# A decoder trunk on one core: both output projections start with four tiles that leave out the last head, and the input is turned ahead of the gate weights

### What is the reference?

```python
def trunk(x, ...):
    for i in range(DEPTH):
        h = rms_norm(x, norm_mix_g[i])
        if i % 2 == 0:
            out, C, n, m = mlstm_mixer(h, ...)   # ends: (hs * sigmoid(o)) @ w_out
        else:
            out, S = hgrn2_mixer(h, ...)         # ends: (o * silu(g)) @ w_out
        x = x + out
        x = x + swiglu_ffn(rms_norm(x, norm_ffn_g[i]), w_up[i], w_down[i])
    y = rms_norm(x, norm_final_g)
```

### What was edited?

Each output projection is cut into a first phase of ten weight tiles and a second of eight. The first four of the ten leave out the last two k blocks: they run 14, close, and are added to x. After the wait for the last head follow output tile 4 whole, a small tile that adds the two missing k blocks of output tiles 0 and 1, output tile 5, a small tile for 2 and 3, and output tiles 6 and 7. A small tile has 4 blocks and 12 matmuls. The wait for the store of the second mixer's states moves in ScalarE's order from ahead of the third tile to behind the seventh of the ten. At the start TensorE turns nine parts of the input before the first gate matmul instead of six, and the sums for the norm follow the first weight tile. The diff, cut to its core:

```diff
+class FirstTiles(Phase):
+    ORDER = (0, 1, 2, 3, 4, (0, 1), 5, (2, 3), 6, 7)
+    def __init__(self, name, base, raw_before, weights):
+        super().__init__(name, base, 1, len(self.ORDER), KT, 3, raw_before, weights, weights.rearrange("(k p) m -> p k m", p=P), None)
+    def small(self, s):
+        return isinstance(self.ORDER[s], tuple)
+    def slot(self, s):
+        return 3 if s == self.per - 1 else s % 3
+    def landed(self, it, s):
+        return self.raw_before[self.slot(s)] + (1 if s == self.per - 1 else s // 3 + 1)
+    def blocks(self, s):
+        return 4 if self.small(s) else KT - 2 if s < 4 else KT
+    def source(self, s):
+        if self.small(s):
+            return self.rows[:, KT - 2:KT, self.ORDER[s][0] * P:(self.ORDER[s][1] + 1) * P]
+        return self.rows[:, 0:self.blocks(s), self.ORDER[s] * P:(self.ORDER[s] + 1) * P]
...
+    def project(name, weights):
+        base = phases[-1].end
+        phases.append(FirstTiles(name + "_first", base, list(raw), weights))
+        for s in range(phases[-1].per):
+            raw[phases[-1].slot(s)] += 1
+        add(name, 2, 4, KT, weights, 0, [((8 + s) * P, 4 * P) for s in range(4)])
+        phases[-1].first_tile = 8
...
-    add("m_out", 4, 4, KT, w_m_out, 0, [(s * P, 4 * P) for s in range(4)])
+    project("m_out", w_m_out)
...
+        SQUARES_AT = (4, 6, 8, 11, 13, 15)
+        GATES_AT = {9: (0, 3), 10: (3, 6), 11: (6, 8), 12: (8, 10), 13: (10, 12), 14: (12, 13), 15: (13, 14), 16: (14, 15), 17: (15, 16)}
+        TILE_0_AT = {12: (0, 1), 13: (1, 3), 14: (3, 6), 15: (6, 9), 16: (9, 13), 17: (13, 16)}
...
+        def load_first(sp, ph, s):
+            sp.wait_ge(lo_done, 2 * (ph.base + s - 2))
+            shape = 2 if ph.small(s) else ph.blocks(s)
+            sp.dma_start(raw[:, ph.slot(s), 0:ph.blocks(s) * P].rearrange("p (k m) -> p k m", k=shape),
+                         ph.source(s)).then_inc(raw_landed[ph.slot(s)], 16)
...
-        def product_steps(pe, ph, s, ks, hi, lo, before_k=None):
-            out = bank[s % ph.banks][:, 0:T]
+        def product_steps(pe, ph, s, ks, hi, lo, before_k=None, b=None):
+            out = bank[s % ph.banks if b is None else b][:, 0:T]
...
-        def products(pe, ph, it, s, hi, lo, before_k=None):
+        def small_tile(pe, ph, s, outs):
+            pe.wait_ge(lo_done, 2 * (ph.base + s + 1))
+            for t, out in enumerate(outs):
+                for i in range(2):
+                    c = slice((2 * i + t) * P, (2 * i + t + 1) * P)
+                    k = KT - 2 + i
+                    pe.matmul(out, w_hi[:, s % 2, c], g_hi[:, k, :], start=(i == 0), stop=False)
+                    pe.matmul(out, w_hi[:, s % 2, c], g_lo[:, k, :], start=False, stop=False)
+                    last = pe.matmul(out, w_lo[:, s % 2, c], g_hi[:, k, :], start=False, stop=(i == 1))
+            last.then_inc(gemm_done, 1)
...
             for ph in phases:
+                if ph is M_FIRST or ph is H_FIRST:
+                    for s in range(ph.per):
+                        if ph is M_FIRST and ph.slot(s) == 3:
+                            sp.wait_ge(C_stored, MH * 32)
+                        load_first(sp, ph, s)
+                    continue
                 for s in range(ph.per):
-                    if ph is M_OUT and s == 3:
-                        sp.wait_ge(C_stored, MH * 32)
                     load_tile(sp, ph, 0, s)
                 if ph.iters > 1:
...
-                if j == 5:
+                if j == 8:
                     act.wait_ge(wg_landed, 16)
...
                 for s in range(4):
-                    if not (ph is H_OUT and s < 2):
-                        split_high(act, ph, 0, s)
-                    if s in boundary:
-                        boundary[s]()
-                    if s == 1 and ph is H_OUT:
-                        act.wait_ge(S_stored, HH * 32)
+                    split_high(act, ph, 0, s)
+                    if s == 0 and first:
+                        x_tile_act(act, r, first - 2, 0)
+                        x_tile_act(act, r, first - 1, 1)
                     if s and r is not None:
-                        x_tile_act(act, r, s - 1, (s - 1) % 2)
+                        x_tile_act(act, r, first + s - 1, (s - 1) % 2)
                     if s > 1 and r == 4:
                         keep_y(s - 2, s % 2)
                 with act.Fori(1, ph.iters) as it:
                     for s in range(4):
                         split_high(act, ph, it, s)
                         if r is not None:
-                            x_tile_act(act, r, it * 4 + s - 1, (s - 1) % 2)
...
+            def first_norms(ph, r):
+                for s in range(4, ph.per):
+                    split_high(act, ph, 0, s)
+                    if s == 6:
+                        if ph is H_FIRST:
+                            act.wait_ge(S_stored, HH * 32)
+                        x_tile_act(act, r, 0, 0)
+                        x_tile_act(act, r, 1, 1)
+                    if s == 8:
+                        x_tile_act(act, r, 2, 0)
+                        x_tile_act(act, r, 3, 1)
+                    if s == 9:
+                        x_tile_act(act, r, 4, 0)
+                        x_tile_act(act, r, 5, 1)
+            split_high(act, M_FIRST, 0, 0)
+            m6(MH - 1)
+            split_high(act, M_FIRST, 0, 1)
+            m7(MH - 1)
+            split_high(act, M_FIRST, 0, 2)
+            split_high(act, M_FIRST, 0, 3)
+            first_norms(M_FIRST, 1)
+            x_phase(M_OUT, 1)
...
             def h_end():
-                split_high(act, H_OUT, 0, 1)
+                split_high(act, H_FIRST, 0, 1)
                 h5(HH - 1)
                 h6(HH - 1)
                 h9(HH - 2)
                 act.wait_ge(evac_done, H_IN.end)
                 act.activation(hg_sig, hg, ACT.Sigmoid).then_inc(g_gsig, 1)
                 act.preload_act_table_set(EXP_LN_SET)
+                split_high(act, H_FIRST, 0, 2)
                 h10(HH - 2)
                 h7(HH - 1)
+                split_high(act, H_FIRST, 0, 3)
                 h8(HH - 1)
                 h9(HH - 1)
                 h10(HH - 1)
-            x_phase(H_OUT, 3, {0: h_end})
+            h_end()
+            first_norms(H_FIRST, 3)
+            x_phase(H_OUT, 3)
...
-                if j == 5:
+                if j == 8:
...
-                if j == 13:
-                    dve.wait_ge(sq_cols_ready, 1)
-                    dve.tensor_tensor(sq_sums, sq_cols[:, 0:6:2], sq_cols[:, 1:6:2], ALU.add)
-                    dve.drain()
-                    for b, n in enumerate((P, P, TS)):
-                        last = dve.tensor_scalar(sq_diag[:, b * P:b * P + n], ident[:, 0:n], sq_sums[:, b:b + 1], None, ALU.mult)
-                    last.then_inc(sq_diag_ready, 1)
             dve.sem_inc(sumsq_ready, KT)
             split_low(dve, M_IN, 0, 1)
+            dve.wait_ge(sq_cols_ready, 1)
+            dve.tensor_tensor(sq_sums, sq_cols[:, 0:6:2], sq_cols[:, 1:6:2], ALU.add)
+            dve.drain()
+            for b, n in enumerate((P, P, TS)):
+                last = dve.tensor_scalar(sq_diag[:, b * P:b * P + n], ident[:, 0:n], sq_sums[:, b:b + 1], None, ALU.mult)
+            last.then_inc(sq_diag_ready, 1)
...
+            def first_add(ph, s, outs):
+                dve.wait_ge(gemm_done, ph.base + s + 1)
+                tiles = ph.ORDER[s] if ph.small(s) else (ph.ORDER[s],)
+                for j, out in zip(tiles, outs):
+                    last = dve.tensor_tensor(x[:, j, :], x[:, j, :], out[:, 0:T], ALU.add)
+                last.then_inc(evac_done, 1)
+            def first_norm(ph, r, s, tiles):
+                dve.wait_ge(evac_done, ph.base + s + 1)
+                for j in tiles:
+                    dve.sem_inc(x_done, 1)
+                    x_tile_dve(dve, r, j, j % 2, j == 0)
+            def first_rest(ph, r, small_outs):
+                split_low(dve, ph, 0, 4)
+                first_add(ph, 3, bank[1:2])
+                split_low(dve, ph, 0, 5)
+                split_low(dve, ph, 0, 6)
+                first_add(ph, 4, bank[0:1])
+                first_add(ph, 5, small_outs)
+                first_norm(ph, r, 5, (0, 1))
+                split_low(dve, ph, 0, 7)
+                split_low(dve, ph, 0, 8)
+                first_add(ph, 6, bank[1:2])
+                first_add(ph, 7, small_outs)
+                first_norm(ph, r, 7, (2, 3))
+                split_low(dve, ph, 0, 9)
+                first_norm(ph, r, 7, (4, 5))
+                first_add(ph, 8, bank[0:1])
...
-                    if not (ph is H_OUT and s < 2):
-                        split_low(dve, ph, 0, s)
+                    split_low(dve, ph, 0, s)
                     if s in boundary:
                         boundary[s]()
+                    if s == 0 and ph.first_tile:
+                        first = M_FIRST if ph is M_OUT else H_FIRST
+                        first_add(first, 9, bank[1:2])
```

(170 more changed lines are left out.)

### What does the profiler show before the change?

How to read it: one execution, slowest core, us unless ns; L and a number is a source line. 1 busy time by engine, 2 the same in 40 slices (tenths; PEclk the granted TensorE clock), 3 DMA queues, 4 the chain that set the end, 5 groups by cost and what they waited for, 6 DMA issues and landing times.

```text
span 3134.7 us, 58211 instructions
## 1 busy us (share of the span) xinstructions
PE 3082.4 (98%) x23124; PEld 3037.3 (97%) x23124; DVE 1791.6 (57%) x3128; ACT 1169.5 (37%) x1658; POOL 74.4 (2%) x132
## 2 busy tenths in 40 slices
PE   7999999999999999999999999989999999999998
PEld 6999989999999999999999999989999999999997
DVE  6666665555445544555687888755555345544554
ACT  4433333333223332334455555534333233322333
POOL 2000000000000000000000000000000000000000
PEclk9999999999999999999999999989999999999999
DMA  6564636555555555555555565545555555555543
GB/s 158 149 190 136 191 111 184 146 152 147 148 148 148 151 154 150 148 141 141 159 159 160 141 167 156 149 127 150 148 147 150 153 145 153 149 149 148 147 134 114
DMA packets 856561, 470.15 MB, mean 150 GB/s; under 512 B 10424, under 2 KB 846144, under 8 KB 856480
## 3 DMA queue, kind: packets, MB, share of 16 engines
q1 hardware_dynamic: 844080, 433.09, 50.2%
q0 software_dynamic: 10144, 35.74, 3.7%
q10 hardware_dynamic: 2256, 0.19, 0.1%
HBM read 447.46 MB, written 21.53 MB: 150 GB/s over the span
## 4 chain that ended last, share of the span: by engine, by line
PE 97%; DVE 1%; DMA 1%; ACT 0%; issue 0%; DVEq 0%; ACTq 0%; POOL 0%; POOLq 0%
PE bank L390 31%; PE bank L392 30%; PE bank L391 30%; PE bank L1718 1%; DMA arena<-in_mlstm_w_in_dram 0%; PE bank L1766 0%; PE bank L1772 0%; PE bank L1610 0%; PE bank L1764 0%; PE bank L1561 0%; PE bank L1599 0%; PE bank L1750 0%; PE bank L1592 0%; PE bank L1630 0%; DVE w_lo L380 0%
## 5 line engine op out<-in xcount | busy, mean ns | idle before, releaser
L390 PE MATMUL bank<-h_hi,w_hi 128*128 128x320 f32 x4608 | 1433.5, 311 | 5.8 <-DVE w_lo L380 4.9
L391 PE MATMUL bank<-h_lo,w_hi 128*128 128x320 f32 x4608 | 1424.5, 309 | 0.1
L392 PE MATMUL bank<-h_hi,w_lo 128*128 128x320 f32 x4608 | 1424.5, 309 | 0.0
L373 ACT ACTIVATE w_hi<-raw 128x1024 fp32r<-128x1024 f32 (+1 forms) x832 | 818.8, 1032 | 778.1 <-PE bank L392 774.6
L380 DVE TENSOR_TENSOR w_lo<-raw,w_hi 128x1024 fp32r<-128x1024 f32 (+1 forms) x832 | 963.3, 1199 | 199.3 <-ACT w_hi L373 198.6
L390 PEld LDWEIGHTS bank<-h_hi,w_hi 128*128 128x128 f32 x4608 | 865.8, 188 | 22.7 <-issue 16.6
L391 PEld LDWEIGHTS bank<-h_lo,w_hi 128*128 128x128 f32 x4608 | 866.0, 188 | 1.6 <-issue 1.3
L392 PEld LDWEIGHTS bank<-h_hi,w_lo 128*128 128x128 f32 x4608 | 865.7, 188 | 0.0
L390 PE MATMUL bank<-g_hi,w_hi 128*128 128x320 f32 x1920 | 598.5, 312 | 14.0 <-DVE w_lo L380 6.4
L391 PE MATMUL bank<-g_lo,w_hi 128*128 128x320 f32 x1920 | 596.2, 311 | 0.0
L392 PE MATMUL bank<-g_hi,w_lo 128*128 128x320 f32 x1920 | 596.2, 310 | 0.0
(11 more groups left out here) (318 smaller groups left out, 1446.8 us busy)
## 6 DMA issues: line engine op xcount, KB each, us to landing
raw<-in_ffn_w_up_dram SPq DMA_DIRECT2D x176, 1024.0 KB, 5.7
raw<-in_ffn_w_down_dram SPq DMA_DIRECT2D x64, 1024.0 KB, 5.8
raw<-in_hgrn_w_in_dram SPq DMA_DIRECT2D x64, 1024.0 KB, 6.3
raw<-in_mlstm_w_in_dram SPq DMA_DIRECT2D x48, 1024.0 KB, 6.1
raw<-in_ffn_w_down_dram SPq DMA_DIRECT2D x32, 768.0 KB, 5.0
raw<-in_mlstm_w_out_dram SPq DMA_DIRECT2D x16, 1024.0 KB, 6.0
raw<-in_hgrn_w_out_dram SPq DMA_DIRECT2D x16, 1024.0 KB, 5.8
raw<-in_state_mlstm_C_dram POOLq DMA_DIRECT2D x8, 1024.0 KB, 9.1
```

Of the source, the lines that this page charges most:

```text
L373: act.activation(w_hi[:, s % 2, part], raw[:, s % ph.ring, part], ACT.Copy).then_inc(hi_done, 1)
L390: pe.matmul(out, tile_hi, hi[:, k, :], start=(k == 0), stop=False)
L391: pe.matmul(out, tile_hi, lo[:, k, :], start=False, stop=False)
L392: last = pe.matmul(out, tile_lo, hi[:, k, :], start=False, stop=(k == ph.k - 1))
```

### What were the times without the change?

| | before |
|---|---|
| time, median of 3 runs | 3136.4 us |
| the profiled execution: its time, its span | 3136.22 us, 3134.7 us |
| PE busy | 3082.4 us (98%), 23124 matmuls |
| DVE busy | 1791.6 us (57%) |
| ACT busy | 1169.5 us (37%) |
| mean granted clock of TensorE | 0.994 |
| chain that ended last | PE 97%, DVE 1%, DMA 1% |

### What happened to the run time?

Faster: a run takes 0.63% less time than it did.

The changed kernel takes 3118.19 us (median of 4 runs, 3117.88 to 3118.68) against 3137.61 us of the kernel before, run beside it (4 runs, 3136.33 to 3138.96): a ratio of 0.9937, 95% interval 0.9925 to 0.9949, or 19.4 us less. The profiled execution has a span of 3116.9 us, 17.8 us less than before, and a mean granted clock of 0.997.

The account below looks back on a forecast made before the run. The prediction took TensorE to bound the kernel, so only its idle time and slow stretches could be won. Terms of 11.6 + 4.2 + 2 + 2 - 2.8 - 2 = 15 us gave 3121 us, range 3114 to 3130 us.

Parts of the forecast that it names:

- the sum: Whole kernel: 11.6 + 4.2 + 2 + 2 - 2.8 - 2 = 15 us gained, so 3121 us.
- the start: Kernel start: only 2 us of the 4.2 us wait for the gate weights' low part would be won.
- the clock: TensorE's granted clock: fewer idle gaps should give back some 2 us.
- Four tiles ahead of the last head: Both output projections: 12.3 us more TensorE work in the second, 18.5 us in the first, covering both last-head waits.
- the split no longer behind the state's store: Second output projection: the third weight tile's split no longer waits for the state's store; that tile's wait was 6.4 us.
- 11.6 us and 4.2 us of waiting: TensorE idle time expected to go: 11.6 us around the second projection's boundary, 4.2 us in the first projection.
- A small tile: Output projections: about 0.7 us of new TensorE wait behind each of four small tiles, 2.8 us in all.
- VectorE's longer order: In the last head: sums, splits and the state's update ahead of the fifth tile should cost about 2 us more.
- The other way that was feared: VectorE's order makes tiles three, five and ten of both projections 3 us late each; 3 us lost at start; about 3139 us.

### Why was the prediction right?

The prediction was 3121 us with a range of 3114 to 3130 us; 3118.2 us was measured. The main cause was the one it named: TensorE, which bounds the kernel, stood idle at the end of the HGRN2 mixer, and the change gives it work there and takes a store out of its way. Of the 17.8 us between the two profiled spans 14.2 us lie in the second output projection (151.4 to 137.2 us). With that projection changed alone the kernel took 3125.1 us instead of 3137.8 us.

Set against the sum: the idle time of the two projections was to fall by 11 us net (15.8 us of waits gone, 4.8 us of new ones) and fell by 10.4; the start was to give 2 us and gave 1.9; the clock was to give 2 us and gave 6.4 in the projections; 1.1 us were lost between them. So the mechanism held, but two of the terms came out by another path than the one named, which is luck in part.

- Four tiles ahead of the last head, and the split no longer behind the state's store, were forecast to end the waits together. They do, and each has its own half: with only the store's wait moved (and VectorE's order suited to it) the second projection got 6.2 us shorter and the kernel took 3131.9 us; with only the store's wait put back into the changed kernel that projection was 7.1 us shorter than before and the kernel took 3126.3 us; with both it is 14.2 us. The four tiles alone leave a wait of 6.4 us for the store; the moved wait alone leaves 3.4 us for the last head.
- 11.6 us and 4.2 us of waiting were to go from the two projections. The second one's idle time fell by 9.8 us net of new waits. In the first the wait of 4.2 us for the last head is gone, but 3.6 us of new ones came (2.1 us and twice 0.71 us, below), so its idle time fell by only 0.6 us.
- A small tile (12 matmuls that add the two missing k blocks of two output tiles) was priced at 0.7 us of new wait, because its matmuls end before the next tile's first half is split by ScalarE and VectorE. All four show a gap of 0.71 us. The figures given for it, 1.03 + 1.2 - 1.8 us, make less than 0.5 us; in the kernel after the split began 0.25 us after the small tile did (2082.53 and 2082.78 us of the span), and that is the rest.
- VectorE's longer order was to cost 2 us, by the state's update ahead of the fifth tile. There it cost 0.5 us, in the second projection. It cost 2.1 us at a place that was not named: in the first projection the third tile's split stands behind the update of the sample states (eight instructions, 3.1 us). The first projection therefore gained little, 2.6 us, of which 2.0 us are clock. The kernel after's chain there (start us, us, what) stands below. The other way that was feared (3 us late at three tiles of each projection, and 3 us lost at the start) did not come; by the other terms of the sum it makes about 3142 us and not the 3139 given.

```profile
460.87 0.90 DVE g_lo L1252 x2
461.76 3.13 DVE raw L1211 x8
464.90 0.40 DVE x L1320
465.29 1.01 DVE w_lo L429
```

VectorE holds TensorE up here: the last head's values are ready at 461.8 us, but the split that TensorE waits for begins at 465.3 us. No run moved that update, so the 2.1 us are read from the chain alone.
- The term that was mis-sized is the clock, forecast at 2 us. TensorE's busy time for the same matmuls fell by 4.4 us in the second projection and by 2.0 us in the first, 6.4 us in all; at the start it rose by 0.9 us. The forecast gave no working for its 2 us and did not count the matmuls behind each gap: in the second projection, after 3.4 us and after 6.4 us of idling, they started every 0.27 us instead of every 0.147 us, the lower of the two clock levels (1.2 against 2.4 GHz), 12 behind the first and some 22 behind the second; in the first projection it was some 22 behind the 4.2 us. In the kernel before (start us, us, instruction, idle time before it):

```profile
2072.11 0.64 PE L390 MATMUL bank<-g_hi,w_hi 128*128 128x320 f32 x1 [3.36 <-DVE g_lo L1426]
2072.55 0.47 PE L391 MATMUL bank<-g_lo,w_hi 128*128 128x320 f32 x1
2072.81 0.47 PE L392 MATMUL bank<-g_hi,w_lo 128*128 128x320 f32 x1
...
2082.12 0.64 PE L390 MATMUL bank<-g_hi,w_hi 128*128 128x320 f32 x1 [6.44 <-DVE w_lo L380]
...
2088.07 0.31 PE L391 MATMUL bank<-g_lo,w_hi 128*128 128x320 f32 x1
2088.22 0.31 PE L392 MATMUL bank<-g_hi,w_lo 128*128 128x320 f32 x1
```

- The start was put at 2 us of the 4.2 us wait for the gate weights; the two profiles show 1.9 us there, but not by that wait. It fell by 3.0 us (to 1.2), and the wait for room to turn the input into, ahead of it, grew by 3.1 us (0.9 to 4.0), behind the early wait of the norm's squares (on ScalarE) for the whole input, which the forecast had named. What is left came from shorter waits for the first weight tiles' split (3.4 to 1.4 us in all) and for the input (7.8 to 6.9 us), less the 0.9 us of busy time. So this term came out by luck. The start was not run by itself, nor was the first projection. Three executions with the old order reached the first loop at 83.5 to 86.7 us, two with the new one at 81.6 and 81.7 us, so the gain may be larger in most runs than in the two compared.
- Not forecast: 1.1 us lost between the projections, where TensorE stands idle twice (1.9 us) instead of once (0.8 us) without a wait that the profile shows. It need not be due to the change: the kernel before with only the store's wait moved has two such gaps there too (1.8 us), and its code up to the second projection is the old one. The cause stays open.

### What carries over to other kernels?

When a wait on the bounding engine is to be filled with other work, list every condition that stands ahead of the next piece of work in each engine's own order: here the wait for a store that the next piece did not need cost 6 to 7 us of 14.2, and filling the gap alone left a wait of 6.4 us. Price a wait of TensorE with the matmuls behind it, which can run at half the rate. A piece of work that is split off is only free if it lasts as long as the preparation of the next piece: 12 matmuls (1.8 us) were too short for a split that needs 2.3 us for its first half, and TensorE waited 0.7 us.

### What did the runs show of the hardware?

The clock does not answer to the length of a gap alone. The same code of the first projection, after the same wait, ran on at full rate in the kernel after; in the run of the changed kernel with only the wait for the store put back (ahead of the fifth tile's split in the second projection; 3126.3 us) it fell to half rate four matmuls later, for 12 matmuls. The kernel after:

```profile
466.35 0.42 PE L439 MATMUL bank<-g_hi,w_hi 128*128 128x320 f32 x1 [2.14 <-DVE w_lo L429]
...
467.04 0.31 PE L440 MATMUL bank<-g_lo,w_hi 128*128 128x320 f32 x1
467.19 0.31 PE L441 MATMUL bank<-g_hi,w_lo 128*128 128x320 f32 x1
```

The run with the store's wait put back:

```profile
466.40 0.41 PE L439 MATMUL bank<-g_hi,w_hi 128*128 128x320 f32 x1 [2.13 <-DVE w_lo L429]
...
467.10 0.46 PE L440 MATMUL bank<-g_lo,w_hi 128*128 128x320 f32 x1
467.36 0.47 PE L441 MATMUL bank<-g_hi,w_lo 128*128 128x320 f32 x1
```

The granted clock is 1.00 in the first projection's stretch of the one and 0.99 in that of the other, and the latter has 1.5 us more of busy time. And behind the same wait of 6.4 us in the second projection some 11 matmuls ran at half rate in that run, where the kernel before had some 22. The wait of 2.7 us at the old start did the same: matmuls went on at full rate behind it in the profile of before, at half rate in two other kernels with the old start (the kernel before with only the store's wait moved, and with only the second projection changed), whose granted clock over the start is 0.92 and 0.94 instead of 0.98. The Trainium skill, page "TensorE: Matmul & The Clock Gate", Part 1, says of the start of a kernel that the number of slow matmuls varies from run to run of the same kernel. These traces show the like behind a gap inside the kernel (none and 12 behind the gap of 2.1 us), but between kernels that share the code there: each kernel has one trace. The times fit it too: the changed kernel's runs lie within 0.8 us of each other, those of the kernel before, run beside it, within 2.6 us (4 runs each). That the clock makes this spread is not shown.
